# Issue order of the expert weight loads: gate/up and down of one expert together, instead of pair by pair

## The chip, the cores and the metric

The kernel runs on one core of one Trainium2 chip. The metric is the device time of one execution in microseconds (us). The program moves its data with DMA queues, computes matrix products on TensorE (PE in the rows), and uses VectorE (DVE), ScalarE (ACT) and hardly any GpSimd (POOL). SyncE (SP) computes nothing: it waits for semaphores and issues loads.

## The reference

Two decoder layers over 256 tokens of width 1024. Each layer has a mixer (a recurrent block in layer 0, causal attention in layer 1), then a mixture of experts, then a gated per-layer embedding. The part that matters here is the mixture of experts: every token goes to 8 of 64 experts, and every expert has a gate and an up matrix (1024 x 256 each) and a down matrix (256 x 1024).

```python
def step(acc, blk):
    tok, wt, e = blk
    xs = xt[tok]
    hdn = jax.nn.silu(xs @ w_gate[e]) * (xs @ w_up[e])
    y = (hdn @ w_down[e]).astype(jnp.float32) * wt[:, None]
    return acc.at[tok].add(y), None

acc, _ = lax.scan(step, jnp.zeros((N, D), jnp.float32),
                  (buf_tok.reshape(n_blocks, M), buf_w.reshape(n_blocks, M), blk_e))
shared = (jax.nn.silu(xt @ s_gate) * (xt @ s_up)) @ s_down
```

All weights are float32. An expert's gate and up matrices together are one load of 2048 KB, its down matrix is one load of 1024 KB.

## The kernel before

A layer's 64 experts are put into a list of places, 0 to 63; `order` holds which expert stands in which place. TensorE works through the list in 26 groups, and then in a short loop over the last four places. A group holds 2 experts, or 4 (groups 3, 5, 8, 13, 17 and 21), whose rows of tokens share the 128 rows of one tile; groups 10 and 11 are the shared expert for the two halves of the tokens and hold no place of the list. For this layout the groups of 4 hold places 6-9 (group 3), 12-15 (5), 20-23 (8), 28-31 (13), 38-41 (17) and 48-51 (21).

For one group TensorE first multiplies by the gate/up weights of all its experts (it waits for all these loads of the group, L616), then does transposes, gathers for later groups and the scatter of the group before, and then multiplies by the down weights (it waits for the group's down loads, L656). `gu_mm` counts groups whose gate/up products are done, `down_mm` counts two for each group whose down products are done (L629, L669).

The weights of the list's places lie in 7 slots of SBUF of one expert each (`SLOT_OF`). Place p from 6 on takes the slot of an expert that an earlier group used; `FREED_BY[p]` is that group. So the gate/up load of place p may be issued when `gu_mm` says that group FREED_BY[p] is done with its gate/up weights, and the down load when `down_mm` says the same of its down weights. FREED_BY is 0, 0, 1, 1, 2, 2 for places 6 to 11, 3 for places 12 to 15, 4, 4 for 16 and 17, 5 for 18 to 21, 6, 6 for 22 and 23, 11 and 12 for places 32 and 33, 12 and 13 for 34 and 35, and 13 for 36 to 38.

SyncE issues all these loads on its one queue, in program order: a wait holds back everything that stands behind it in its program. `expert_loop` (L357) does it for places 6 to 59 in a loop over pairs of places, and for the last four in a hardware loop that the change does not touch. `gate_up` (L321) and `down` (L324) issue one load each. Each pair of places shares one semaphore for its gate/ups and one for its downs, so that a group waits for whole pairs. `value_load` reads the number of an expert out of `order` into a register.

Of the kernel before, what the change touches and what calls it, by code (L numbers as in the profile page):

```python
# [40 lines left out]
NE, NG, EPG = 64, 8, 8  # L41
# [17 lines left out]
FIXED = 6  # L59
# [5 lines left out]
TAIL = STARTS[GROUPS]  # L65
# [5 lines left out]
def ring():  # L71

    slots, freed, freed_by = [2, 3, 0, 6, 5, 1], [], []
    for g in range(GROUPS):
        for p in range(STARTS[g], STARTS[g + 1]):
            if p >= FIXED:
                slots.append(freed[p - FIXED])
            freed.append(slots[p])
            freed_by.append(g)
        if g == SHARED_AT + 1:  # L80
            freed.append(SHARED_SLOT)
            freed_by.append(g)
    return slots + freed[TAIL - FIXED:NE - FIXED], [-1] * FIXED + freed_by[:NE - FIXED]
# [3 lines left out]
SLOT_OF, FREED_BY = ring()  # L87
# [28 lines left out]
def build(nc, xt_d, x_d, pt_d, cst_d, cstb_d, chan_d, rows_d, tab_d, win_d, gates_d, wout_d, shared_d,  # L116
          router_d, experts_d, ple_d, pgate_d, wkv_d, wq_d, wo_d, out_d):
    ctx = ExitStack()
    with ctx:
        def sb(name, shape, dt=F32):  # L120
            return ctx.enter_context(nc.sbuf_tensor(name, shape, dt))

        def sem(name):
            return ctx.enter_context(nc.semaphore(name))
# [30 lines left out]
        order = sb("order", [1, LAYERS, NE], I32)  # L155
# [81 lines left out]
        def S(name):  # L237
            if name not in names:
                names[name] = sem(name)
            return names[name]  # L240
# [9 lines left out]
        def E(s):  # L250
            if s == 5:
                return flat
            u = 15 if s == 6 else 3 * s
            return W[:, u:u + 3, :].rearrange("p a n -> p (a n)")
# [32 lines left out]
        def unit(name):  # L287
            return W[:, loaded_at[name][0], :]
# [27 lines left out]
        @block.sync  # L316
        def _(sp):
            def load(name, src):
                sp.dma_start(unit(name), src).then_inc(unit_sem[loaded_at[name][0]], 16)

            def gate_up(L, p, src):  # L321
                sp.dma_start(E(SLOT_OF[p])[:, 0:GU], src[:, 0:GU]).then_inc(S(f"gu{p // 2 % 4}_loaded_{L}"), 16)

            def down(L, p, src):  # L324
                sp.dma_start(E(SLOT_OF[p])[:, GU:EXPERT], src[:, GU:EXPERT]).then_inc(S(f"down{p // 2 % 4}_loaded_{L}"), 16)

            def expert(L, p):
                gate_up(L, p, experts_d[L, p])
                down(L, p, experts_d[L, p])

            def chosen(L, e):
                return experts_d[L, bass.ds(e, 1)].rearrange("a p n -> (a p) n")

            for j in range(2):
                sp.dma_start(xT[:, 4 * j:4 * j + 4, :], xt_d[:, 4 * j:4 * j + 4, :]).then_inc(S(f"xT{j}_loaded"), 16)
                sp.dma_start(unit("win0")[:, 1024 * j:1024 * j + 1024], win_d[0, :, 1024 * j:1024 * j + 1024]
                             ).then_inc(S(f"win0_{j}_loaded"), 16)
            for i in range(1, 4):
                load(f"win{i}", win_d[i])
            load("gates0", gates_d[0])  # L340
            load("gates1", gates_d[1])
            for i in range(4, 8):
                load(f"win{i}", win_d[i])
            for i in range(4):
                load(f"wout{i}", wout_d[i])
            sp.dma_start(cst[:, :], cst_d).then_inc(small, 16)
            sp.dma_start(bconst[:, :, :], cstb_d).then_inc(small, 16)
            sp.dma_start(x_res[:, :, :], x_d).then_inc(x_in, 16)
            expert(0, 3)
            sp.wait_ge(S("xb_mm"), KC)  # L350
            expert(0, 2)
            sp.wait_ge(S("gate_mm"), KC)
            expert(0, 5)
            sp.wait_ge(S("yb_mm"), 6)
            expert(0, 0)

            def expert_loop(L):  # L357

                sp.wait_ge(S("sorted_mm"), L + 1)
                down(L, 4, experts_d[L, 4])  # L360
                sp.wait_ge(S("ordered"), L + 1)
                for q in range(FIXED, TAIL, 2):
                    es = [sp.value_load(order[0:1, L, p:p + 1], min_val=0, max_val=NE - 1) for p in (q, q + 1)]  # L363
                    for p, e in zip((q, q + 1), es):
                        sp.wait_ge(S(f"gu_mm_{L}"), FREED_BY[p] + 1)
                        gate_up(L, p, chosen(L, e))
                    for p, e in zip((q, q + 1), es):
                        sp.wait_ge(S(f"down_mm_{L}"), 2 * FREED_BY[p] + 2)
                        down(L, p, chosen(L, e))
                sp.wait_ge(S("table"), L + 1)  # L370
                n = sp.value_load(tab[0:1, L, 0, TABLE - 1:TABLE], min_val=NITER_MIN, max_val=NITER_MAX)
                with sp.Fori(0, n) as i:
                    for b in range(2):
                        ps = [sp.value_load(tab[0:1, L, 1, bass.ds(i * 4 + 2 * b + s, 1)], min_val=0, max_val=NE - 1)
                              for s in range(2)]
                        es = [sp.value_load(order[0:1, L, bass.ds(q, 1)], min_val=0, max_val=NE - 1) for q in ps]
                        freed = sp.value_load(tab[0:1, L, 2, bass.ds(i * 2 + b, 1)], min_val=1, max_val=4 * NE)
                        sp.wait_ge(S(f"gu_mm_{L}"), freed)
                        for s in range(2):
                            gate_up(L, TAIL + 2 * b + s, chosen(L, es[s]))  # L380
                        freed = sp.value_load(tab[0:1, L, 3, bass.ds(i * 2 + b, 1)], min_val=1, max_val=4 * NE)
                        sp.wait_ge(S(f"down_mm_{L}"), freed)
                        for s in range(2):
                            down(L, TAIL + 2 * b + s, chosen(L, es[s]))
                sp.wait_ge(S(f"down_mm_{L}"), 2 * IN_GROUP[TAIL - 1] + 2)
                load(f"ple_{L}", ple_d[L])
                for i in range(4):
                    load(f"pg{i}_{L}", pgate_d[L, i])
                load(f"ln2_{L}", rows_d[(4 * L + 2) * D:(4 * L + 4) * D].rearrange("(a l) -> a l", a=1).broadcast_to([P, 2 * D]))
                return n  # L390

            sp.wait_ge(S("mix_mm"), 2 * TC)
            expert(0, 1)
            for i in range(3):
                load(f"sh{i}_0", shared_d[0, i])
            sp.wait_ge(S("x1_out"), 2 * TC)
            gate_up(0, 4, experts_d[0, 4])
            n = expert_loop(0)
            for i in range(3):
                load(f"wk{i}", wkv_d[0, i])  # L400
            last = sp.value_load(tab[0:1, 0, 0, TABLE - 2:TABLE - 1], min_val=NITER_MIN - 1, max_val=NITER_MAX - 1)
            sp.wait_ge(S("down_mm_0"), last * 4 + (2 * GROUPS + 2))
            load("wk3", wkv_d[0, 3])
            load("wq0", wq_d[0])
            load("wq1", wq_d[1])
            load("wq2", wq_d[2])
            load("wq3", wq_d[3])
            load("wv0", wkv_d[1, 0])
            sp.wait_ge(S("down_mm_0"), n * 4 + 2 * GROUPS)
            for i in range(1, 4):  # L410
                load(f"wv{i}", wkv_d[1, i])
            sp.wait_ge(S("ple_mm"), 1)
            sp.wait_ge(S("pgate_mm"), TC * 2)
            for i in range(4):
                load(f"wo{i}", wo_d[i])
            sp.wait_ge(S("k_mm"), TC * 2)
            sp.wait_ge(S("x2_out"), TC * 2)
            expert(1, 1)
            sp.wait_ge(S("q_mm"), TC * 2)
            for i in range(3):  # L420
                load(f"sh{i}_1", shared_d[1, i])
            sp.wait_ge(S("v_mm"), TC * 2)
            expert(1, 2)
            expert(1, 3)
            sp.wait_ge(S("value_mm"), NH)
            gate_up(1, 4, experts_d[1, 4])
            sp.wait_ge(S("mix_mm"), 4 + 2 * TC)
            expert(1, 0)
            expert(1, 5)
            expert_loop(1)  # L430
            for c in range(TC):
                for h in range(2):
                    sp.wait_ge(S("x_out"), 4 + 2 * c + h + 1)
                    sp.dma_start(out_d[0, P * c:P * c + P, HALF * h:HALF * h + HALF],
                                 x_res[:, c, HALF * h:HALF * h + HALF]).then_inc(out_s, 16)
            sp.wait_ge(out_s, 16 * TC * 2)
# [1162 lines left out]
```

## Time and profile before

| | us |
|---|---|
| median of 3 runs | 1296.66 (1294.29 to 1297.07) |
| profiled execution | 1292.43 |
| its span, first to last instruction | 1290.5 |
| PE busy | 1189.0 (92% of the span) |
| 461.63 MB moved by DMA | mean 358 GB/s |
| granted TensorE clock, mean | 0.964 |

The span is cut into four views further below: the chain of waits (what released what, followed back from the last instruction), the waits of one engine, the instructions in order of time (for SyncE these are the loads that it issues, and `x2` merges two of them; the second number is the time from the start of the first to the end of the last), and the busy time by stretches. For the loads of one source line in a stretch, the view of that line gives the time from issue to landing.

The layer-0 mixture of experts runs from about 130 to 593 us of the span, that of layer 1 from about 785 to 1248 us.

### The profile page before, as it was taken

To read this page: it belongs to the slowest core of one execution; us is meant where nothing else is said; L and a number is where in the kernel's file an instruction comes from. 1 tells how busy PE (TensorE), PEld (TensorE's weight loads), DVE (VectorE), ACT (ScalarE), POOL (GpSimd) and SP (SyncE) were. 2 spreads that over 40 slices of the span, in tenths; PEclk is the share of its full clock that TensorE was granted. 3 is DMA by queue.
4 is the path that set the end of the run, shared out by engine and by line. 5 is a ranking of instruction groups with operands and counts; after the bars stand their busy time and mean duration, and the time that the engine had idled before them with its cause. 6 is when DMAs were issued, how large, how long until landed. Compare 5 with 4: busy or idle time off the path is not lost.

```text
span 1290.5 us, 15196 instructions
## 1 busy us (share of the span) xinstructions
PE 1189.0 (92%) x5886; PEld 600.6 (47%) x5886; DVE 406.2 (31%) x1088; ACT 258.5 (20%) x464; POOL 0.7 (0%) x9
## 2 busy tenths in 40 slices
PE   7998997969998969999999998979699999969998
PEld 6865443425453434444544554534345444434443
DVE  4756231222222222324312254322122231312251
ACT  1512221201121211112312421211111211211121
POOL 0000000000000000000000000000000000000000
PEclk9998998989998989999999999989899999989999
DMA  9956799999999999999522366999999999999960
GB/s 366 425 196 251 314 423 425 423 426 427 385 405 426 426 422 425 426 423 421 236 98 98 148 280 250 426 427 425 426 424 385 403 424 426 428 424 425 425 263 33
DMA packets 46441, 461.63 MB, mean 358 GB/s; under 512 B 5281, under 2 KB 5538, under 8 KB 7202
## 3 DMA queue, kind: packets, MB, share of 16 engines
q1 hardware_dynamic: 45216, 456.88, 84.8%
q10 hardware_dynamic: 1154, 3.79, 0.8%
q8 instruction: 47, 0.77, 0.2%
q14 instruction: 24, 0.20, 0.0%
HBM read 459.60 MB, written 1.05 MB: 357 GB/s over the span
## 4 chain that ended last, share of the span: by engine, by line
PE 80%; DMA 13%; issue 3%; DVE 2%; DVEq 1%; ACT 1%; SPq 0%
PE ps L442 77%; DMA weights<-in_experts 12%; PE ps L519 1%; PE ps L646 1%; PE ps L652 1%; DVEq L1366 1%; DMA weights<-in_win 1%; ACT y_hi L844 0%; PE ps L783 0%; ACT xT L844 0%; DVE x_res L1174 0%; DVE sorting L1198 0%; DVE onehot L1374 0%; SPq L363 0%; DVE y_lo L1318 0%
## 5 line engine op out<-in xcount | busy, mean ns | idle before, releaser
L442 PE MATMUL ps<-weights,xT 128*64 128x512 f32 (+2 forms) x2048 | 525.3, 628 | 68.5 <-DMA weights<-in_experts 45.1
L442 PEld LDWEIGHTS ps<-weights,xT 128*64 128x64 f32 (+2 forms) x2048 | 178.1, 142 | 341.7 <-issue 338.0
L442 PE MATMUL ps<-weights,scratch 128*64 128x512 f32 (+2 forms) x1024 | 261.6, 597 | 0.8 <-DVE scratch L1311 0.8
L442 PE MATMUL ps<-scratch,xT 128*64 128x512 f32 (+2 forms) x384 | 157.1, 565 | 0.0
L1318 DVE SCALAR_TENSOR_TENSOR y_lo<-ps,slot_weight,y_hi 128x512 fp32r<-128x512 f32 x112 | 84.1, 751 | 157.5 <-ACT y_hi L844 157.5
L442 PEld LDWEIGHTS ps<-weights,scratch 128*64 128x64 f32 (+2 forms) x1024 | 82.4, 136 | 107.7 <-issue 107.1
L844 ACT ACTIVATE y_hi<-ps,slot_weight 128x512 fp32r<-128x512 f32 x112 | 77.0, 687 | 251.3 <-PE ps L442 251.3
L1308 DVE TENSOR_TENSOR scratch<-scratch,ps 128x256 f32<-128x256 f32 x56 | 23.6, 421 | 326.4 <-ACT scratch L844 326.4
L844 ACT ACTIVATE scratch<-ps 128x256 f32<-128x256 f32 (+2 forms) x68 | 26.8, 394 | 455.9 <-PE ps L442 455.8
L844 ACT ACTIVATE xT<-ps 128x512 f32<-128x512 f32 x132 | 78.2, 597 | 108.8 <-PE ps L442 85.6
L442 PE MATMUL ps<-onehot,x_hi 128*128 128x256 f32 x448 | 94.2, 292 | 4.0 <-DVE onehot L1234 4.0
L442 PE MATMUL ps<-onehot,x_lo 128*128 128x256 f32 x448 | 90.8, 284 | 0.0
L442 PEld LDWEIGHTS ps<-onehot,x_hi 128*128 128x128 f32 x448 | 71.5, 192 | 27.0 <-issue 25.0
L442 PE MATMUL ps<-y_hi,onehot_T 128*128 128x512 f32 x224 | 78.7, 432 | 3.3 <-DVE y_lo L1318 3.3
L442 PEld LDWEIGHTS ps<-scratch,xT 128*64 128x64 f32 (+2 forms) x384 | 50.9, 148 | 58.6 <-issue 57.3
L442 PE MATMUL ps<-scratch 128*64 128x512 f32 (+1 forms) x160 | 72.8, 597 | 0.0
L442 PEld LDWEIGHTS ps<-onehot,x_lo 128*128 128x128 f32 x448 | 70.3, 193 | 0.0
L442 PE MATMUL ps<-y_lo,onehot_T 128*128 128x512 f32 x224 | 70.0, 394 | 0.0
L442 PE MATMUL ps<-xT,weights 128*128 128x256 f32 x256 | 57.5, 388 | 9.0 <-DMA weights<-in_win 9.0
L1311 DVE COPY scratch<-ps 128x256 f32<-128x256 f32 x56 | 23.8, 424 | 119.9 <-PE ps L646 119.9
L442 PEld LDWEIGHTS ps<-xT,weights 128*128 128x128 f32 x256 | 49.9, 195 | 16.1 <-DMA weights<-in_win 9.0
L442 PEld LDWEIGHTS ps<-y_hi,onehot_T 128*128 128x128 f32 x224 | 34.2, 190 | 29.0 <-issue 28.8
(171 smaller groups left out, 688.5 us busy)
## 6 DMA issues: line engine op xcount, KB each, us to landing
weights<-in_experts SPq DMA_DIRECT2D x108, 2048.0 KB, 21.9
weights<-in_experts SPq DMA_DIRECT2D x108, 1024.0 KB, 22.9
scratch<-in_experts SPq DMA_DIRECT2D x20, 2048.0 KB, 22.6
scratch<-in_experts SPq DMA_DIRECT2D x20, 1024.0 KB, 25.7
weights<-in_pgate SPq DMA_DIRECT2D x8, 1024.0 KB, 27.5
weights<-in_wkv SPq DMA_DIRECT2D x8, 1024.0 KB, 27.6
weights<-in_win SPq DMA_DIRECT2D x7, 1024.0 KB, 20.8
weights<-in_shared SPq DMA_DIRECT2D x6, 1024.0 KB, 10.5
```

Source lines behind the costliest of these rows:

```text
L442: return nc.tensor.matmul(out, lhsT, rhs, start=first, stop=last, skip_group_check=shared_bank)
L519: m = nc.tensor.transpose(PS[:, b + j, k * P:k * P + P], src[:, c, (4 * j + k) * P:(4 * j + k + 1) * P], ident)
L646: m = nc.tensor.transpose(PS[:, 6, f * P:f * P + P], hh[:, f * P:f * P + P], ident)
L652: m = nc.tensor.transpose(PS[:, 7, (2 + c) * P:(3 + c) * P], ohw[:, c, :], ident)
L844: return nc.scalar.activation(out, in_, f, **kw)
L1308: v.tensor_tensor(hh, sg, PS[:, 6, DE:2 * DE], ALU.mult).then_inc(S(f"hidden_{L}"), 1)
L1311: v.tensor_copy(hT.rearrange("p f s -> p (f s)"), PS[:, 6, 0:DE]).then_inc(S(f"hidT_{L}"), 1)
L1318: v.scalar_tensor_tensor(y_lo[:, half(h)], PS[:, 4 + h, :], wslot[:, 0:1], y_hi[:, half(h)].bitcast(F32), ALU.mult, ALU.subtract).then_inc ...
L1366: return dve.value_load(tab[0:1, L, row, bass.ds(at, 1)], min_val=0, max_val=top)
```

## The change

In the loop over places 6 to 59, SyncE handles one place at a time: it reads the expert's number, waits for the slot's gate/up part, issues the gate/up load, waits for the slot's down part, issues the down load, and goes to the next place. Before, it read two numbers, issued (with their waits) both gate/up loads of the pair, and then both down loads. The waits themselves, the slots, the loads' sizes and the semaphores that they count on stay the same, and so do all other engines' programs.

```diff
-                for q in range(FIXED, TAIL, 2):
-                    es = [sp.value_load(order[0:1, L, p:p + 1], min_val=0, max_val=NE - 1) for p in (q, q + 1)]
-                    for p, e in zip((q, q + 1), es):
-                        sp.wait_ge(S(f"gu_mm_{L}"), FREED_BY[p] + 1)
-                        gate_up(L, p, chosen(L, e))
-                    for p, e in zip((q, q + 1), es):
-                        sp.wait_ge(S(f"down_mm_{L}"), 2 * FREED_BY[p] + 2)
-                        down(L, p, chosen(L, e))
+                for q in range(FIXED, TAIL):
+                    e = sp.value_load(order[0:1, L, q:q + 1], min_val=0, max_val=NE - 1)
+                    sp.wait_ge(S(f"gu_mm_{L}"), FREED_BY[q] + 1)
+                    gate_up(L, q, chosen(L, e))
+                    sp.wait_ge(S(f"down_mm_{L}"), 2 * FREED_BY[q] + 2)
+                    down(L, q, chosen(L, e))
```

## Rows read from the trace of the kernel before

**Rows 1.** The page, part 4: the chain that ended last, by line.

```profile
PE ps L442 77%; DMA weights<-in_experts 12%; PE ps L519 1%; PE ps L646 1%; PE ps L652 1%; DVEq L1366 1%; DMA weights<-in_win 1%; ACT y_hi L844 0%; PE ps L783 0%; ACT xT L844 0%; DVE x_res L1174 0%; DVE sorting L1198 0%; DVE onehot L1374 0%; SPq L363 0%; DVE y_lo L1318 0%
```

**Rows 2.** TensorE's waits: for whom, us in total, times, longest us.

```profile
PE ps L442 <- DMA weights<-in_experts: 45.1, 6, 11.4
PE ps L442 <- issue: 20.9, 2, 10.6
```

**Rows 3.** The chain of waits in order of time: start us, us, what.

```profile
194.36 17.68 DMA weights<-in_experts
...
261.68 10.62 issue
...
450.10 34.00 DMA weights<-in_experts
...
1105.04 33.67 DMA weights<-in_experts
```

**Rows 4.** TensorE in order of time, 470 to 485 us: start, us, instruction [idle before].

```profile
484.23 1.03 PE L442 MATMUL ps<-weights,xT 128*32 128x512 f32 x1 [11.45 <-DMA weights<-in_experts]
```

**Rows 5.** SyncE's issues in order of time, 135 to 200 us.

```profile
139.42 0.88 SPq L322 DMA_DIRECT2D weights<-in_experts  x2
145.04 0.85 SPq L325 DMA_DIRECT2D weights<-in_experts  x2
151.92 0.85 SPq L322 DMA_DIRECT2D weights<-in_experts  x2
161.81 0.88 SPq L325 DMA_DIRECT2D weights<-in_experts  x2
...
181.82 0.85 SPq L322 DMA_DIRECT2D weights<-in_experts  x2
191.68 0.85 SPq L325 DMA_DIRECT2D weights<-in_experts  x2
```

**Rows 6.** Busy time by stretches; the last two numbers are DMA share and GB/s.

```profile
196.00:320.00 124.00, 105.95 (x578) 49.03 (x575) 28.89 (x78) 19.49 (x33) 0.00 (x0) 0.92 1.01 425
336.00:344.00 8.00, 8.00 (x40) 3.57 (x38) 2.25 (x7) 0.39 (x1) 0.00 (x0) 1.00 0.69 260
...
364.00:370.00 6.00, 6.00 (x32) 1.87 (x26) 2.45 (x9) 0.20 (x1) 0.00 (x0) 1.00 0.91 313
370.00:480.00 110.00, 98.64 (x536) 45.71 (x532) 30.38 (x82) 19.49 (x33) 0.00 (x0) 0.96 1.01 426
```

**Rows 7.** Line 325, 135 to 137 us: the one down load issued at 135.68.

```profile
DMA to landing us min/median/max: 4.9/4.9/4.9
```

**Rows 8.** Line 322, 139 to 141 us: gate/ups of places 6 and 7.

```profile
DMA to landing us min/median/max: 7.6/9.7/11.9
```

**Rows 9.** Line 325, 145.5 to 146 us: place 7's down, issued at 145.56.

```profile
DMA to landing us min/median/max: 12.4/12.4/12.4
```

**Rows 10.** Line 322, 234 to 235 us: two gate/ups, issued at 234.16 and 234.68.

```profile
DMA to landing us min/median/max: 18.4/20.6/22.7
```

**Rows 11.** Line 325, 235 to 236.5 us: their downs, issued at 235.20 and 235.71.

```profile
DMA to landing us min/median/max: 24.7/25.7/26.7
```

**Rows 12.** Line 325: downs of places 30 and 31, issued at 304.19 and 304.70.

```profile
DMA to landing us min/median/max: 29.5/30.5/31.5
```

**Rows 13.** SyncE's issues in order of time, 320 to 372 us.

```profile
324.07 16.91 SPq L322 DMA_DIRECT2D weights<-in_experts  x2
341.16 5.93 SPq L325 DMA_DIRECT2D weights<-in_experts  x2
...
363.64 0.33 SPq L325 DMA_DIRECT2D scratch<-in_experts  x1
```

**Rows 14.** TensorE in order of time, 329 to 334 us: group 11's down products.

```profile
329.84 3.60 PE L442 MATMUL ps<-weights,scratch 128*128 128x512 f32 x8
```

**Rows 15.** Line 322, 340 to 341 us: place 33's gate/up, issued at 340.64.

```profile
DMA to landing us min/median/max: 7.5/7.5/7.5
```

**Rows 16.** Line 325: downs of places 36 and 37, issued at 366.32 and 366.84.

```profile
DMA to landing us min/median/max: 17.0/18.0/18.9
```

## The prediction

> **What bounds the kernel now.** I read the chain of waits first. TensorE's own work is 77% of it, and 12% is time in which the chain stands on an expert load [rows 1]; no other line has more than 1%. So two things can move the end: TensorE's work, which the change leaves alone, and the moment at which an expert's weights land. TensorE's waits then say how often: 6 waits on expert loads, 45.1 us, and 2 that the profile gives no name, 20.9 us [rows 2]. In order of time these are four in each layer, and each stands at the gate/up products of a group of four experts: group 5 (the chain stands on the load issued at 194.36, which lands at 212.04), group 8 (the unnamed 10.62 us from 261.68, which ends when the last gate/up of group 8 lands), group 17, and group 21 (issued at 450.10, landed at 484.10) [rows 3]. Group 21 starts at 484.23 after 11.45 us of idleness [rows 4], and behind it no wait for an expert load follows in the layer. Layer 1 shows the same, its last such load landing at 1105.04 + 33.67 = 1138.71 [rows 3].
>
> So a layer ends when the last gate/up load of group 21, place 51, has landed, plus TensorE work that does not change. The rest of the question is what the change does to that landing.
>
> That load stands in a queue. From 196 to 320 us, and again from 370 to 480, the DMA engines are busy the whole time at 425 GB/s [rows 6]; 2048 KB at that rate is 4.9 us, 1024 KB 2.5 us. The landings bear it out: two gate/ups and the two downs behind them land about 4.8, 2.5 and 2.5 us apart [rows 10, 11], in the order of issue, and 18 to 27 us after it. Where such a backlog stands, an earlier or later issue changes nothing; only the order of the bytes and the time in which the queue is empty do. It was empty in part in two places: at the start of the list, where loads land 7.6 us after issue [rows 8], and between 336 and 370 us, where the share is 0.69 and 0.91 [rows 6]. There the shared expert (groups 10 and 11) keeps TensorE busy for two groups without freeing a slot of the ring.
>
> **The change, part by part.** *Loads of expert numbers.* The same reads, one before each expert instead of two before each pair. They run on SyncE, whose next issue is covered by the backlog; where the queue is dry the next issue still comes more than 2 us before the load ahead has landed. Nothing, unless that cover is gone; then well under 1 us at each dry place.
>
> *Order of the bytes.* Before, the two pairs of a group of four stand as g48 g49 d48 d49 g50 g51 (g for gate/up, d for down), then d50 d51. After, they stand as g48 d48 g49 d49 g50 d50 g51, then d51. One more down is ahead of g51: 2.5 us later, while TensorE finishes a group's downs 9.9 us after its gate/ups (151.92 to 161.81, the issues that these two ends release [rows 5]), and waits for no down. Plus 2.5 us in every group of four, which stays at the layer's end because group 21 is the last that waits. Groups of two absorb it: no wait of TensorE stands at them [rows 2, 3].
>
> *New waits ahead of gate/ups at the start of the list.* SyncE now waits for a slot's down part before it may issue the next gate/up, which was free long before; queued behind that wait is the whole rest of the list. The price of an empty queue is the start-up: a down issued at 135.68 into an empty queue lands 4.9 us later [rows 7], so 2.4 us beside its 2.5; the gate/up at 340.64 takes 7.5 [rows 15], so 2.6 beside its 4.9. I take 2.5. Now layer 0 by its issue times [rows 5]: g6 lands at 139.4 + 7.6 = 147.0 as before. d6 can't be issued before 145.0 (its slot's downs end then), so its data start at 147.5, 0.5 dry, and land at 150.0. g7 154.9, d7 157.4, g8 162.3. d8 can't be issued before 161.8: data at 164.3, 2.0 dry, landed 166.8. Before, g9 filled this hole. g9 171.7, d9 174.2, g10 179.1, d10 181.6, g11 186.5, d11 189.0, g12 193.9. d12 is free at 191.7: 0.3 dry, landed 196.7. g13 201.6, d13 204.1, g14 209.0, d14 211.5, g15 216.4. Before it was 212.0 [rows 3]: 4.4 us later, 2.5 from the order and 1.9 from the queue. The dry time alone is 2.8; but the old queue lost 1.1 us of its own here (d7, issued at 145.56, landed 12.4 later at 158.0 [rows 9], where the sizes behind g6 give 156.9), which an empty queue can absorb. If it isn't absorbed, the queue is 3.0 later. So 1.9 to 3.0.
>
> Here one page can be held against the trace. The Trainium skill, "DMA: Bandwidth & Descriptors", section "Anatomy of one DMA", fits a fixed cost of about 2.0 us plus bytes over 436 GB/s, for loads issued by GpSimd. With 2.0 instead of the measured 2.5, the dry times would be 0.0, 1.5 and 0.0, the queue some 1.2 us per layer less late, and the total 2 to 3 us smaller. The rows of SyncE's own loads decide for 2.5.
>
> From there to group 8 the queue has a backlog, so group 8 starts 4.4 later and everything TensorE does behind it too, until group 17.
>
> *The dry stretch at the shared expert.* TensorE is 4.4 later and the queue 1.9. The old order wasted something here: d32's slot was free when group 11's downs ended at 333.44 [rows 14], but d32 was issued at 341.16, behind g33, which waited until 340.64 [rows 13]. The new order issues d32 at about 338 and fills 2.5 us. Against it, what is queued behind the last gate/up of group 8 is one down (2.5 us) shorter, so the queue runs dry that much earlier in relation to TensorE. By rows: d31 landed at 304.70 + 31.5 = 336.2 [rows 12], now 338.1. g32 343.0, d32 345.5. g33 is issued at 345.0, its data start at 347.5 (2.0 dry), 352.4. d33 is issued at 351.2 (346.76 before): 1.2 dry, 356.2. g34 361.1, d34 363.6, g35 368.5. d35 is issued at 368.0 (363.64 before): 2.0 dry, 373.0. g36, d36, g37, d37: 387.8. Before, d37 landed at 366.84 + 18.9 = 385.7 [rows 16]. So the queue is 2.1 late instead of 1.9: 0.2 us. The other end: of the 5.1 us that the old landings lost here (49.5 us for 44.4 us of bytes), the engines stood idle on average only 0.31 x 8 + 0.09 x 6 = 3.0 [rows 6]; 2.1 were one engine lagging. If that comes on top again, 2.3. So 0.2 to 2.3.
>
> *Sum.* Behind this the backlog holds to place 51. Per layer 2.5 + 1.9 + 0.2 = 4.6 to 2.5 + 3.0 + 2.3 = 7.8. No row shows whether the lag is absorbed or added, so I take the middle, 6.2. Layer 1 has the same list and the same waits: 12.4 us in all (9.2 to 15.6). The profiled execution (span 1290.5, time 1292.43, 1.9 around it) would go to 1304.8, the median of the runs, 4.2 higher, to 1309.1.
>
> **The rivals.** *Start-ups are hidden* (15%): a down issued while the load ahead is still moving starts without a gap. Then only the order counts, 2 x 2.5: 1301.7. For it: loads with a backlog land without gaps. Against: place 33's 7.5 us.
>
> *The freed down wins* (5%, the other side): d32 and later downs no longer stand behind the second gate/up of a pair whose slots two different groups free, so the stretch from 336 to 370 never runs dry. It would give back 5.1 per layer against the 2.5 of the order, if the start of the list costs nothing: 2 x 2.6 less, 1291.5. It decides if the queue holds a load at every moment from 336 to 370. Against it: g33's wait until 340.64 and d35's until 363.64 stay as they were, and d32 fills only 2.5.
>
> *The order doesn't matter* (6%): loads in flight share the engines instead of following one another, so that g51 lands when it did: 1296.7. Against it: landings 4.8 and 2.5 us apart in issue order.
>
> *It spreads* (4%): TensorE's later starts make further places of the list dry, behind group 17 too, a further 2.5 per layer above the upper bound: 1317.
>
> **How the numbers follow.** 0.2%, about 2.6 us, is what a measurement of this kernel can tell from no change. Forecast 70%, slower. Slower in all: 70 + 15 + 4 = 89%; same 6%; faster 5%. The range goes from the hidden start-ups, 1301, to the upper bound, 1312.3, and as far beyond it as the runs shown lie apart on one side (about 2): 1314. Left out are the 15% of the last three rivals.
>
> **What would show it.** Group 5's gate/up starting near 216.5 with a wait of nearly 12 us instead of 7.4; group 21's near 490.4; a share below 1 between 157 and 165 us; SyncE's d8 at 161.8 ahead of g9; d32 issued near 338. Wrong would be the step on the start if group 5 starts at 214.6, and the step on the dry stretch if the shifts at groups 8 and 21 differ by over 2.5 us. The whole is wrong if group 21 starts before 486.

## The result, and the profile after

The changed kernel takes 1311.99 us (median of 4 runs, 1309.76 to 1314.09); the kernel before takes 1295.49 beside it (4 runs, 1294.29 to 1297.07). The ratio is 1.0126, with a 95% interval of 1.0107 to 1.0145: 16.5 us slower. The forecast was 12.4 us slower, 1309.1. The profiled execution of the changed kernel took 1311.64 with a span of 1309.7, which is 19.2 more than the span before; the profiled execution of before (1292.43) lies under all four of its timed runs.

Where the time went stands in TensorE's waits, for whom, us in total, times, longest us. The lines of the program behind the loop moved up by two, so that L440 is the L442 of before:

```profile
PE ps L440 <- DMA weights<-in_experts: 60.6, 6, 12.8
PE ps L440 <- issue: 24.2, 2, 12.4
```

The same eight waits as before [rows 2], now 84.8 us instead of 66.0: 18.8 us more, where the span grew by 19.2. The chain of waits in order of time (start us, us, what) has them at the same groups:

```profile
196.62 20.37 DMA weights<-in_experts
...
265.62 11.84 issue
...
456.86 34.41 DMA weights<-in_experts
...
1122.58 34.52 DMA weights<-in_experts
```

The last gate/up of group 5 lands at 196.62 + 20.37 = 216.99 (212.04 before), that of group 21 at 491.27 (484.10), in layer 1 at 1157.10 (1138.71) [rows 3]. TensorE in order of time, at the starts of groups 5 and 21 (start, us, instruction, idle before):

```profile
217.12 1.94 PE L440 MATMUL ps<-weights,xT 128*32 128x512 f32 x8 [12.68 <-DMA weights<-in_experts]
```

```profile
491.40 1.03 PE L440 MATMUL ps<-weights,xT 128*32 128x512 f32 x1 [11.86 <-DMA weights<-in_experts]
```

Group 5 waits 12.68 us; group 21 waits about as long as before [rows 4], but starts 7.2 us later, because all of TensorE's work between the two is later too.

SyncE's issues in order of time at the start of the list:

```profile
139.11 0.35 SPq L322 DMA_DIRECT2D weights<-in_experts  x1
144.74 0.34 SPq L325 DMA_DIRECT2D weights<-in_experts  x1
145.84 0.34 SPq L322 DMA_DIRECT2D weights<-in_experts  x1
146.36 0.33 SPq L325 DMA_DIRECT2D weights<-in_experts  x1
151.61 0.34 SPq L322 DMA_DIRECT2D weights<-in_experts  x1
161.50 0.33 SPq L325 DMA_DIRECT2D weights<-in_experts  x1
162.59 0.34 SPq L322 DMA_DIRECT2D weights<-in_experts  x1
```

They are g6, d6, g7, d7, g8, d8 and g9. d8 goes out at 161.50, and g9 behind it at 162.59, where it went out at 152.4 before [rows 5]. From issue to landing d8 takes, by the view of line 325 from 161 to 162 us:

```profile
DMA to landing us min/median/max: 5.2/5.2/5.2
```

It moves 1024 KB, which take 2.5 us in a backlog. Every landing that follows here is an issue time plus such a time to landing.

The busy time by stretches (the last three numbers are granted clock, DMA share and GB/s) of the kernel before,

```profile
141.00:196.00 55.00, 54.78 (x332) 26.29 (x334) 19.20 (x58) 11.44 (x19) 0.00 (x0) 1.00 1.00 420
...
336.00:376.00 40.00, 40.00 (x250) 17.89 (x248) 11.36 (x32) 6.99 (x12) 0.00 (x0) 1.00 0.93 375
```

and of the changed one:

```profile
141.00:196.00 55.00, 55.00 (x332) 26.21 (x334) 18.88 (x57) 11.43 (x19) 0.00 (x0) 1.00 0.98 400
336.00:382.00 46.00, 46.00 (x268) 20.07 (x268) 14.68 (x41) 8.36 (x14) 0.00 (x0) 1.00 0.91 364
```

At the 425 GB/s of a full queue, the start of the list lost 55 x 20 / 425 = 2.6 us more than before. The stretch at the shared expert lost 46 x 61 / 425 = 6.6 us instead of 40 x 50 / 425 = 4.7.

How late the queue is shows in the landing of downs that close a stretch, which have the same bytes ahead of them in both kernels. In us, and less the time by which the list's first load, g6, was issued later (-0.3 in layer 0, 9.8 in layer 1):

| load | layer 0, before and after | later | layer 1, before and after | later |
|---|---|---|---|---|
| d9 | 172.7, 174.7 | 2.3 | 827.6, 839.5 | 2.1 |
| d15 | 217.0, 219.5 | 2.8 | 871.9, 884.6 | 2.9 |
| d31 | 336.2, 338.9 | 3.0 | 991.0, 1004.7 | 3.9 |
| d37 | 385.8, 390.5 | 5.0 | 1040.3, 1056.3 | 6.1 |
| d51 | 489.1, 493.8 | 5.0 | 1143.7, 1159.6 | 6.1 |
| g51 | 484.1, 491.3 | 7.5 | 1138.7, 1157.1 | 8.6 |

The queue is 2.8 and 2.9 us later after the start of the list (d15), 3.0 and 3.9 ahead of the stretch at the shared expert (d31), and 2.0 and 2.2 more behind it (d37). g51 has one down (2.5) more ahead of it.

### The profile page after: what moved, and what is told of

Its sections match the earlier page's. It is cut to its first block, busy times and chain, and to the rows that moved or that the text cites. A ratio compares the mean times of both kernels' runs of the same rounds, so it can differ in the third digit from the quotient of the medians.

```text
span 1309.7 us, 15196 instructions
## 1 busy us (share of the span) xinstructions
PE 1189.5 (91%) x5886; PEld 601.3 (46%) x5886; DVE 406.1 (31%) x1088; ACT 258.3 (20%) x464; POOL 0.7 (0%) x9
## 4 chain that ended last, share of the span: by engine, by line
PE 80%; DMA 13%; issue 3%; DVE 2%; DVEq 1%; SPq 1%; ACT 1%
PE ps L440 77%; DMA weights<-in_experts 13%; PE ps L517 1%; PE ps L644 1%; PE ps L650 1%; DVEq L1364 1%; DMA weights<-in_win 1%; SPq L325 0%; ACT y_hi L842 0%; PE ps L781 0%; SPq L363 0%; ACT xT L842 0%; SPq L322 0%; DVE onehot L1372 0%; DVE y_lo L1316 0%
## 5 line engine op out<-in xcount | busy, mean ns | idle before, releaser
L440 PE MATMUL ps<-weights,xT 128*64 128x512 f32 (+2 forms) x2048 | 524.7, 625 | 87.3 <-DMA weights<-in_experts 60.6
L440 PEld LDWEIGHTS ps<-weights,xT 128*64 128x64 f32 (+2 forms) x2048 | 178.0, 141 | 360.0 <-issue 355.8
L440 PE MATMUL ps<-weights,scratch 128*64 128x512 f32 (+2 forms) x1024 | 261.6, 597 | 0.8 <-DVE scratch L1309 0.8
L440 PE MATMUL ps<-scratch,xT 128*64 128x512 f32 (+2 forms) x384 | 160.3, 575 | 0.0
L440 PEld LDWEIGHTS ps<-weights,scratch 128*64 128x64 f32 (+2 forms) x1024 | 82.4, 136 | 107.7 <-issue 107.1
L440 PE MATMUL ps<-onehot,x_hi 128*128 128x256 f32 x448 | 94.8, 294 | 4.0 <-DVE onehot L1232 4.0
L440 PE MATMUL ps<-onehot,x_lo 128*128 128x256 f32 x448 | 91.2, 285 | 0.0
L440 PEld LDWEIGHTS ps<-onehot,x_hi 128*128 128x128 f32 x448 | 72.2, 194 | 27.0 <-issue 25.0
L440 PE MATMUL ps<-y_hi,onehot_T 128*128 128x512 f32 x224 | 78.6, 432 | 3.3 <-DVE y_lo L1316 3.3
L440 PEld LDWEIGHTS ps<-scratch,xT 128*64 128x64 f32 (+2 forms) x384 | 51.8, 151 | 58.9 <-issue 57.6
L440 PE MATMUL ps<-scratch 128*64 128x512 f32 (+1 forms) x160 | 72.8, 597 | 0.0
L440 PEld LDWEIGHTS ps<-onehot,x_lo 128*128 128x128 f32 x448 | 70.8, 194 | 0.0
L440 PE MATMUL ps<-y_lo,onehot_T 128*128 128x512 f32 x224 | 70.1, 394 | 0.0
L440 PE MATMUL ps<-xT,weights 128*128 128x256 f32 x256 | 57.3, 387 | 8.9 <-DMA weights<-in_win 8.9
L440 PEld LDWEIGHTS ps<-xT,weights 128*128 128x128 f32 x256 | 49.8, 195 | 15.9 <-DMA weights<-in_win 8.9
L440 PEld LDWEIGHTS ps<-y_hi,onehot_T 128*128 128x128 f32 x224 | 34.2, 190 | 29.0 <-issue 28.8
```

What stands on the lines that cost most here:

```text
L440: return nc.tensor.matmul(out, lhsT, rhs, start=first, stop=last, skip_group_check=shared_bank)
```

## Experiments

The theory is three prices per layer: the start of the list, the dry stretch at the shared expert, and the order of the bytes. The rivals are those of the prediction: start-ups are hidden so that only order counts, the order doesn't matter, or the freed down wins. In the diffs, `pairwise(a, b)` is the loop of before over places a to b - 1, and `single(a, b)` that of the changed kernel. `fours(q)` issues the four gate/ups of places q to q + 3 and then their four downs, and `listed(...)` issues loads in the order written, each behind the wait for its slot. The lines of these helpers are left out. All diffs and times are taken against the kernel before, if nothing else is said.

**The old order for the start of the list.**

```diff
-                for q in range(FIXED, TAIL, 2):
...
+                pairwise(FIXED, 16)
+                single(16, TAIL)
```

> Changed order for places 16 to 59 only; places 6 to 15 keep the pairs of before. Theory (the down waits at the start of the list cost 3.0 us in layer 0 and 3.9 in layer 1 of the changed kernel's loss): the start costs nothing, group 5 starts at the time of before (212.2), and the time lies about 7 us under the changed kernel's 1312, at 1304 to 1306. Rival (only the order of the bytes counts, start-ups are hidden): the start is free anyway, so the time stays that of the changed kernel, 1311 to 1313.

Measured: 1304.69 (1303.81 to 1307.2), ratio 1.0075 [1.0056, 1.0094]. That is 9.4 us over the kernel before in the same set of runs, where the changed kernel was 16.5 over its own: 7.1 less, as the theory has it, and not 1312. The start of group 5:

```profile
212.09 2.79 PE L477 MATMUL ps<-weights,xT 128*32 128x512 f32 x12 [7.74 <-DMA weights<-in_experts]
```

It stands where it stood before. What is left, 9.4 us, is the order and the shared expert's stretch: counted as in the table, d31 is 0.1 later than before in layer 0 and 0.2 earlier in layer 1, d37 is 1.2 and 2.3 later, and g51 4.1 and 4.9, 2.5 more than the down behind it (d51).

**The new order for places 6 to 11 only.**

```diff
-                for q in range(FIXED, TAIL, 2):
...
+                single(FIXED, 12)
+                pairwise(12, TAIL)
```

> Changed order for places 6 to 11 only, none of which stands in the second pair of a group that waits; from place 12 on the pairs of before. Theory (each down wait ahead of a gate/up lets the queue run dry at d6 and d8): queue and group 5 2.4 to 3 us later, and the same shift kept to the end of the layer: 5 to 6 us over the kernel before, 1300.5 to 1301.5, with a DMA share below 1 between 157 and 165 us. Rival (start-ups are hidden, only order counts): 1295 to 1296, no change.

Measured: 1300.38 (1298.51 to 1301.37), ratio 1.0037 [1.0025, 1.005]: 5.1 us slower. The DMA engines moved 403 GB/s from 141 to 196 us, where it was 420 before, the share around d8 fell below 1 (0.91 from 155 to 167 us), and group 5 started 3.1 later:

```profile
141.00:196.00 55.00, 55.00 (x332) 26.25 (x334) 18.88 (x57) 11.42 (x19) 0.00 (x0) 1.00 0.98 403
```

```profile
215.29 2.74 PE L477 MATMUL ps<-weights,xT 128*32 128x512 f32 x9 [10.86 <-DMA weights<-in_experts]
```

No load that TensorE waits for has changed its place here. Two loads that wait for a slot, with others behind them, cost 2.5 us per layer.

**The new order for one pair.**

```diff
-                for q in range(FIXED, TAIL, 2):
...
+                pairwise(FIXED, 50)
+                single(50, 52)
+                pairwise(52, TAIL)
```

> Changed order for the pair of places 50 and 51 only (the last two experts of group 21). Theory (one more down ahead of the last gate/up that TensorE waits for): group 21 starts 2.5 us later in each layer and nothing else moves; with 0 to 1.3 us more from TensorE's clock behind the longer wait, 5 to 7.5 us over the kernel before, 1300.5 to 1303. Rival (loads in flight share the engines, order doesn't matter): group 21 starts where it did, 1295 to 1296.

Measured: 1300.21 (1299.0 to 1301.17), ratio 1.0038 [1.0021, 1.0055]: 4.9 us slower, 2.5 per layer. Only one load moved, in each layer one down ahead of g51:

```profile
487.17 1.03 PE L478 MATMUL ps<-weights,xT 128*32 128x512 f32 x1 [13.92 <-DMA weights<-in_experts]
```

The wait at group 21 is 13.92 instead of 11.45 us [rows 4], 2.47 more. Loads on this queue land in the order of issue, and the order counts.

**The new order in the dry stretch only.**

```diff
-                for q in range(FIXED, TAIL, 2):
...
+                pairwise(FIXED, 32)
+                single(32, 38)
+                pairwise(38, TAIL)
```

> Changed order for places 32 to 37 only, the stretch in which the queue runs dry behind the shared expert; pairs elsewhere. Theory: d32 is issued 7.5 us earlier and fills 2.5 us, but then d33 and d35 stand ahead of free gate/ups and leave the queue dry themselves (1.2 and 2.1 us), so nothing is gained: d37 lands within 1 us of before and the time stays at 1294 to 1297. Rival (the freed down wins): the dry stretch closes, up to 5.1 us per layer, 1285 to 1290.

Measured: 1292.83 (1291.51 to 1293.8), ratio 0.9979 [0.9969, 0.9988]: 2.4 us faster, a little more than the theory allowed and far from the rival's 5 to 10. d32 goes out at 333.65 instead of 341.16, but the stretch moves as few bytes as before:

```profile
336.00:376.00 40.00, 40.00 (x248) 17.88 (x246) 11.37 (x32) 6.98 (x12) 0.00 (x0) 1.00 0.93 375
```

In this trace d37 lands 0.2 (layer 0) and 0.7 us (layer 1) earlier. The freed down is a gain, but a small one; the rest of the 2.4 us is not located, since the span of this one profiled execution, 1291.5, is no shorter than that of before.

**Four gate/ups ahead of four downs in group 21,** the opposite of the change.

```diff
-                for q in range(FIXED, TAIL, 2):
...
+                pairwise(FIXED, 48)
+                fours(48)
+                pairwise(52, TAIL)
```

> The order of before, but for group 21 all four gate/ups ahead of the four downs (places 48 to 51): the opposite of the change, at one place. Theory (a down ahead of the last gate/up costs 2.5 us): two downs fewer stand ahead of g51, it lands 5.0 us earlier and group 21 starts 5 us earlier in each layer; but the queue is not earlier for what follows, so TensorE then waits for the gate/up of place 55, which landed 2.0 us (layer 0) and 1.5 us (layer 1) ahead of its use in the kernel before. Net 1.5 to 2.4 us per layer, 1290.5 to 1292.5. Rival (order doesn't matter): group 21 starts where it did, 1295 to 1296.

Measured: 1291.03 (1289.01 to 1291.92), ratio 0.9965 [0.995, 0.9979]: 4.0 us faster. TensorE's starts with a wait, from 470 to 530 us, are groups 21, 22 and 23:

```profile
480.61 1.03 PE L478 MATMUL ps<-weights,xT 128*32 128x512 f32 x1 [7.64 <-DMA weights<-in_experts]
...
500.21 7.09 PE L478 MATMUL ps<-weights,xT 128*64 128x512 f32 x32 [1.03 <-DMA weights<-in_experts]
...
514.96 7.09 PE L478 MATMUL ps<-weights,xT 128*64 128x512 f32 x32 [1.56 <-DMA weights<-in_experts]
```

Group 21 waits 3.8 us less, and 2.6 of that come back at groups 22 and 23, which never waited before: an earlier start uses up the lead of the loads behind it, since the queue itself is no earlier. In layer 1 it waits 4.5 less (6.60 instead of 11.13), and 2.0 come back. Together that is 3.7 of the 4.0 us.

**The dry stretch in the order in which slots come free.**

```diff
-                for q in range(FIXED, TAIL, 2):
...
+                pairwise(FIXED, 32)
+                listed(("g", 32), ("d", 32), ("g", 33), ("g", 34), ("d", 33), ("d", 34), ("g", 35),
+                       ("g", 36), ("g", 37), ("d", 35), ("d", 36), ("d", 37))
+                pairwise(38, TAIL)
```

> The order of before, but for places 32 to 37 the loads go in the order in which their slots come free: g32 d32 g33 g34 d33 d34 g35 g36 g37 d35 d36 d37. Theory (a load that waits for its slot keeps freed ones behind it off the queue, and that emptiness is what the stretch loses): d33 and d35 no longer hold back g34, g36 and g37, the dry time shrinks from about 3 to under 1 us, and d37 and everything behind it land 2 to 3.5 us earlier in each layer: 1288.5 to 1291.5. Rival (the loss in the stretch is one engine lagging behind, not emptiness): nothing moves beyond 1 us per layer, 1293 to 1296.

Measured: 1285.84 (1285.4 to 1286.49), ratio 0.9926 [0.9908, 0.9943]: 9.2 us faster, more than the theory's 4 to 7, and nothing like the rival's. SyncE's issues and the stretch's bytes:

```profile
346.58 0.85 SPq L325 DMA_DIRECT2D weights<-in_experts  x2
353.61 0.33 SPq L322 DMA_DIRECT2D scratch<-in_experts  x1
354.70 1.42 SPq L322 DMA_DIRECT2D weights<-in_experts  x2
363.48 0.33 SPq L325 DMA_DIRECT2D scratch<-in_experts  x1
```

```profile
336.00:376.00 40.00, 40.00 (x250) 17.88 (x246) 11.36 (x31) 6.97 (x12) 0.00 (x0) 1.00 1.00 418
```

g36 and g37 go out at 354.70 and 355.8 instead of 365.3 and 365.8, ahead of d35, whose slot is not free before 363.48. The stretch loses 40 x 7 / 425 = 0.7 us instead of 4.7, and d37 lands 4.0 us earlier than before (3.2 in layer 1). These are 7.2 of the 9.2 us; the rest is not located. So nearly all of the 4.7 us come back once no load stands blocked ahead of a free one, with hardly a part that one slow engine would have kept.

**Both of the last two.**

```diff
-                pairwise(38, TAIL)
+                pairwise(38, 48)
+                fours(48)
+                pairwise(52, TAIL)
```

> Both edits, the order by freed slots for places 32 to 37 and the four gate/ups first for group 21. Theory: the queue is 2 to 3.5 us earlier for all places behind 37, and group 21 gains up to 2 more until place 55 binds; the gains add up to 4 to 5.7 us per layer, 1284 to 1287.5. Rival (one of them takes the slack that the other needs): no better than the better of the two, 1288.5 to 1291.

(This diff is against the kernel of the experiment before.) Measured: 1281.54 (1279.31 to 1284.33), ratio 0.9894 [0.9878, 0.991]: 13.5 us faster than the kernel before, and the sum of the two alone (9.2 + 4.0 = 13.2). It is the fastest of all, some 30 us under the changed kernel, with the same loads, slots and waits.

## Why the prediction was right, point by point

**What bounds the kernel: right.** The loss appears in the eight waits that the rows showed, at the same groups.

**Loads of expert numbers, nothing: as far as the rows show, right.** An issue behind such a read comes 1.09 us after the one before it (g9 behind d8), and without one 0.52 (d7 behind g7). At d8 this is covered, since d8 itself lands 4.1 us after g9's issue. No run tests the reads alone.

**Order of the bytes, 2.5 per layer: right.** d51 is 5.0 us late and g51 7.5, 2.5 more. One pair alone costs 4.9 us in two layers.

**The start of the list, 1.9 to 3.0: at the upper end.** By d15 the queue is 2.8 and 2.9 us late. The empty moments came as replayed: d8 landed at 161.50 + 5.2 = 166.7, where the replay had 166.8, and the 1.1 us that the old queue lost around d7 were absorbed there, as the lower end assumed (d7 landed at 158.7, 1.3 behind the replay, and g8 at 163.6). What the lower end missed is that such a loss comes again: g9 and g10 then landed 5.6 us behind the load ahead of each, where 4.9 are their bytes. What takes these 1.3 us was not tried. One candidate stands in the profile, which lists packets of an instruction queue beside those of the loads. From 177 to 180 us, just ahead of g10's landing at 180.2, the view of the DMA queues has one (number of packets, MB, share of the time of 16 engines):

```profile
q8 instruction: 1, 0.02, 2.0%
```

That is 2.0% of 16 x 3 us, about 1 us. In the kernel before such a packet (2.2% from 154 to 157 us) stands ahead of d7's late landing too; ahead of g9's there is only one of half the size. No run tests it.

The Trainium skill, "DMA: Bandwidth & Descriptors", section "Anatomy of one DMA", has about 2.0 us of fixed cost, fitted to loads from GpSimd. The trace differs for d8, a load from SyncE: 5.2 us less its 2.5 us of bytes are 2.7 (in layer 1 d8 takes 4.8, so 2.3), and the measurement decides. The prediction's estimate of what that page's 2.0 us would change was added up wrongly: replayed with 2.0, the dry times are 0.0, 2.0 and 0.3, which is 0.5 us less per layer and not 1.2, so about 1 us in all and not 2 to 3.

**"From there to group 8 the queue has a backlog": wrong,** in a small way. Group 5's later start frees the slots of places 18 and 19 later, and d18 now waits for them at the head of the queue. By the view of line 325 from 235.8 to 236.5 us, where it was issued at 235.93, and from 901 to 902 us (901.3, layer 1), it landed 7.0 and 7.6 us later:

```profile
DMA to landing us min/median/max: 7.0/7.0/7.0
```

```profile
DMA to landing us min/median/max: 7.6/7.6/7.6
```

Its gate/up had landed at 239.4 and 904.8, so the down came 3.6 and 4.0 us behind it, where 2.5 are its bytes: a fourth dry place. Against small losses that the old queue had here too, it adds 0.2 us by d31 in layer 0 and 1.0 in layer 1.

**The dry stretch, 0.2 to 2.3: at the upper end,** 2.0 and 2.2 us (d31 to d37). The mechanism was right: TensorE is later by more than the queue, so that the filling by d32 is lost again, and g33, d33 and d35 find the queue empty or about to be. Loads behind them come late as well, as at the start of the list: g34 and g36 landed 6.2 and 6.4 us behind the load ahead of each, where 4.9 are their bytes. (That the shared expert frees no slot, as the prediction says, holds for group 10 alone; group 11 frees place 32's, as its replay has it.) The size rested on the DMA share, which put only 3.0 us of the old loss down to emptiness and left 2.1 to an engine lagging behind. That reading failed. By bytes the stretch lost 4.7 before and 6.6 after, and with the slots' own order 0.7, so nearly all of it goes with the blocked loads.

**The sum, 4.6 to 7.8 with 6.2 taken: too small.** It should have been taken near its upper end: g51 is 7.5 late in layer 0 and 8.6 in layer 1, the latter above the bound by the fourth dry place. The measured 16.5 us lie above even the upper end of the sum, 15.6. That 1311.99 is within the range all the same is in part luck: the range was built on 1296.66 for the kernel before, which was 1295.49 beside the change, and had 2 us of scatter added.

**A term that was not in the sum: the clock.** The gate/up products of group 21 begin right behind a wait, and they took 9.82 us instead of 8.54. The stretch of 10.8 us from their start, before,

```profile
484.20:495.00 10.80, 10.77 (x82) 4.62 (x83) 0.42 (x1) 1.06 (x3) 0.00 (x0) 0.86 1.03 435
```

and after:

```profile
491.40:502.20 10.80, 10.80 (x72) 3.68 (x73) 0.42 (x1) 0.38 (x1) 0.00 (x0) 0.74 1.02 433
```

The granted clock, which is either 2.4 GHz or half of it, is 0.74 on average instead of 0.86, behind a wait of about the same length (11.86 and 11.45). In layer 1 the same products took 9.71 instead of 8.91. Between the layers, where TensorE pauses for the routing, another 1.4 us were lost, at a granted clock of 0.83 instead of 0.88:

```profile
757.00:785.00 28.00, 22.08 (x104) 15.44 (x103) 17.38 (x69) 8.99 (x15) 0.00 (x0) 0.88 0.55 225
```

```profile
765.00:793.00 28.00, 22.17 (x96) 14.97 (x94) 17.87 (x70) 8.82 (x14) 0.00 (x0) 0.83 0.55 225
```

The span adds up: -0.3 (the list starts earlier) + 7.5 + 1.3 + 1.4 + 8.6 + 0.8 = 19.3 of 19.2 us. But these 3.5 us of clock are not a price of the change that the runs would show: with the new order for places 6 to 11, group 21's products took 8.48 us in layer 0 behind a wait of 11.64, and in the kernel with the slots' own order 8.87 behind 13.95. So the length of the wait does not set them, and what does was not tried. The medians, 16.5 us apart, agree with the prices alone: 7.1 (start, the first experiment) + 4.9 (order, one pair) + 4.2 (the stretch, 2.0 + 2.2, read from the changed kernel's trace) = 16.2. The stretch has no experiment of its own: where it alone has the new order it costs nothing, and its price comes with a TensorE that is later than the queue.

**The rivals.** Hidden start-ups fell with the first two experiments, order that doesn't matter with the one pair. The freed down gains 2.4 us where it stands alone, and nothing in the changed kernel, where TensorE is already late. The spread to further places happened, but ahead of group 8, not behind group 17.

**What was to be seen.** Group 5 was foreseen at 216.5 with a wait of nearly 12 us (217.12, 12.68), group 21 at 490.4 (491.40), d8 at 161.8 (161.50), a share below 1 around d8 (0.92 from 155 to 167 us, 1.01 before), and d32 near 338. For d32, SyncE's issues in the dry stretch show 339.35, with d33 and d35 alone behind their waits:

```profile
329.81 0.33 SPq L322 DMA_DIRECT2D weights<-in_experts  x1
339.35 0.33 SPq L325 DMA_DIRECT2D weights<-in_experts  x1
346.38 0.33 SPq L322 DMA_DIRECT2D weights<-in_experts  x1
352.50 0.33 SPq L325 DMA_DIRECT2D weights<-in_experts  x1
353.59 0.33 SPq L322 DMA_DIRECT2D weights<-in_experts  x1
...
369.39 0.33 SPq L325 DMA_DIRECT2D scratch<-in_experts  x1
370.49 0.33 SPq L322 DMA_DIRECT2D weights<-in_experts  x1
```

## What to carry to other kernels

A queue that issues in program order is as late as its first blocked load, so loads should stand in the order in which their buffers come free, and among free ones in the order in which the compute engine needs them; "everything of one item together" is neither. Wherever the queue has a backlog, a load costs its bytes to what stands behind it, and where it has none, the start-up as well: replaying issue times and bytes load by load gave the price of the order as measured, and the other two short by 1 us (start) and 2 us (stretch) per layer. Where the sum had a range because a loss might be absorbed or come on top, the runs took the upper end in both places.

## What the runs showed of the hardware that was not expected

The DMA share is no measure of lost time in a queue that runs nearly empty. From 141 to 196 us it fell from 1.00 to 0.98 while the bytes fell by 5%, from 420 to 400 GB/s, and in the stretch from 336 us it read 0.93 where the rate was 375 of 425, or 0.88. The bytes agreed with the landings, the share did not. And TensorE's clock came back after waits of equal length at different times, worth up to 1.3 us in one group of products.
